# A hybrid attention block on eight cores: the order of keys, gates and values around the attention pairs

### What is the reference?

```
mod = c @ w_ada + b_ada;  sh1, sc1, gt1, sh2, sc2, gt2 = split(mod, 6)
h = rmsnorm(x, g_mix) * (1 + sc1) + sh1
q_sb, k_sb, v_sb, q_fx, k_fx, v_fx, f = split(h @ w_in)       # 8 + 8 heads of 64
log_f = log_sigmoid(f + b_f);  F = cumsum(log_f)
o_sb: z = q.k / 8; w = sigmoid(z) * prod over later keys of (1 - sigmoid(z)); o = w @ v   # strictly causal
o_fx: z = q.k / 8 + F_t - F_s; o = softmax(z) @ v                                         # causal
g_sb, g_fx = split(sigmoid(h @ w_gate + b_gate))
x = x + gt1 * ((g_sb * (o_sb @ w_out_sb) + g_fx * (o_fx @ w_out_fox)) @ w_o)
h = rmsnorm(x, g_mlp) * (1 + sc2) + sh2
x = x + gt2 * (relu(h @ w_ff1 + b_ff1)**2 @ w_ff2 + b_ff2)
out = rmsnorm(x, g_final)
```

### Which lines change?

It reorders the same work. TensorE computes the keys of pair p + 2 between scores(p) and turn_probs(p), both halves; keys(1) stand with the queries ahead of the first scores. Between turn_probs and values of pairs 0, 1, 2, 3 stand g0, g1, the first and the second half of q_fx; the mod sums move to pair 2. Then come the forgetting logits and v_fx in one block of 8, with the queries' turning behind its first. In pair 4 stand keys(6) and the last mod sums, in pair 5 g2 and the first half of g3, in pair 6 keys(7) in two halves; behind scores(7) the second half of g3, out_sb, and out_fox. `ORDER` follows (q_fx and g3 in two pieces of 2 quarters). Late tiles are loaded by ones and twos between quarters until 22 of 32, and the rest behind the forgetting terms' round trip; their steps on VectorE are spread accordingly. PSUM banks of dense products, values, logits and sums change; `k_f` holds three pairs, and the part of pair 7 is loaded in the place of pair 4's after its scores. The diff, cut to its core (of the orders of ScalarE and VectorE only the new lines and the unchanged ones are shown; blank lines are left out):

```diff
-ORDER = (("v_sb", 4), ("k0", 1), ("q_sb", 4), ("g0", 4), ("k1", 1), ("k2", 1), ("k3", 1), ("g1", 4),
-         ("v_fx", 4), ("q_fx", 4), ("k4", 1), ("g2", 4), ("k5", 1), ("k6", 1), ("k7", 1), ("out_sb", 4), ("g3", 4),
-         ("out_fx", 4), ("wo", 8), ("ff1", 32), ("ff2", 32))
+ORDER = (("v_sb", 4), ("k0", 1), ("q_sb", 4), ("k1", 1), ("k2", 1), ("g0", 4), ("k3", 1), ("g1", 4), ("k4", 1),
+         ("q_fx", 2), ("k5", 1), ("q_fx_end", 2), ("v_fx", 4), ("k6", 1), ("g2", 4), ("g3", 2), ("k7", 1), ("g3_end", 2),
+         ("out_sb", 4), ("out_fx", 4), ("wo", 8), ("ff1", 32), ("ff2", 32))
...
+        if name.endswith("_end"):
+            name, j = name[:-4], j + 2
...
-    f_log = at("f_log", R_KF, [HEADS, T], F32)
-    f_abs = at("f_abs", R_KF + 4 * KB, [HEADS, T], F32)
-    f_low = at("f_low", R_G + 4 * KB, [HEADS, T], F32)
-    f_cum = at("f_cum", R_G + 4 * KB, [HEADS, T], F32)
-    f_parts = at("f_parts", R_KF, [HEADS, 3, T], BF16)
-    k_f = at("k_f", R_KF, [6, PAIRS, T], BF16)
+    f_log = at("f_log", R_ATT, [HEADS, T], F32)
+    f_low = at("f_low", R_ATT + 4 * KB, [HEADS, T], F32)
+    f_abs = at("f_abs", R_ATT + 4 * KB, [HEADS, T], F32)
+    f_parts = at("f_parts", R_ATT + 8 * KB, [HEADS, 3, T], BF16)
+    k_f = at("k_f", R_ATT + 6 * KB, [6, PAIRS - 1, T], BF16)
...
-        Q_BANKS = (0, 7)
-        G_BANKS = (1, 7, 7, 7)
-        V_BANKS = (2, 3, 4, 5)
-        F_BANKS = (0, 1)
+        V_BANKS = (4, 5, 6, 4, 5, 6, 2, 3)
+        F_BANKS = (2, 3)
+        SUM_BANK = 0
...
-            for tiles, quarters in ((2, 4), (3, 4), (3, 5), (11, 1), (3, 1), (4, 4), (6, 0)):
+            for tiles, quarters in ((2, 4), (1, 1), (2, 1), (2, 1), (2, 3), (1, 1), (2, 3), (1, 2), (3, 4), (3, 6), (4, 0)):
...
-            sp.dma_start(k_f[:, :, :], fparts_dram.rearrange("(g h) r t -> (h r) g t", h=2)).then_inc(f_loaded, 16)
-            for i in range(i, FIRST["wo"] + 6):
+            turned = fparts_dram.rearrange("(g h) r t -> (h r) g t", h=2)
+            sp.wait_ge(probs_ready, 2 * PAIRS)
+            sp.dma_start(k_f[:, :, :], turned[:, 0:PAIRS - 1, :]).then_inc(f_loaded, 16)
+            load_late(n, 4 * KT)
+            for i in range(i, FIRST["k7"]):
+                load_quarter(i)
+            sp.wait_ge(scores_done, 2 * PAIRS + 2)
+            sp.dma_start(k_f[:, 0, :], turned[:, PAIRS - 1, :]).then_inc(f_loaded, 16)
+            for i in range(FIRST["k7"], FIRST["wo"] + 6):
...
+                    pe.wait_ge(v_fx_copied, 6)
+                if p == 2 * PAIRS - 1:
+                    pe.wait_ge(f_loaded, 32)
...
+            pe.wait_ge(v_sb_copied, TB)
+            own_dense("q_sb")
             pe.wait_ge(shift_copied, 1)
-            own_dense("q_sb", Q_BANKS[0])
-            pe.wait_ge(v_sb_copied, TB)
-            own_dense("g0", G_BANKS[0], 0, 2)
+            keys(1, 0)
             turn_queries(0)
-            own_dense("g0", G_BANKS[0], 2, KT)
-            for p in range(PAIRS - 1):
+            keys(1, 1)
+            for p in range(PAIRS):
                 scores(p)
-                keys(p + 1, 0)
+                if p == PAIRS - 1:
+                    pe.wait_ge(mod_made, 3)
+                keys(p + 2, 0)
+                keys(p + 2, 1)
                 turn_probs(p)
-                if p == 1:
-                    pe.wait_ge(ada_used, 3 * KT)
-                    mod_sums(7, 0, ada_sum[2])
-                keys(p + 1, 1)
-                if p == 1:
+                if p == 0:
+                    own_dense("g0")
+                elif p == 1:
+                    pe.wait_ge(gate_copied, 1)
+                    own_dense("g1")
+                elif p == 2:
+                    pe.wait_ge(k_copied, 7)
                     pe.wait_ge(ada_used, 4 * KT)
-                    mod_sums(7, KT, ada_sum[3]).then_inc(mod_summed, 1)
+                    mod_sums(SUM_BANK, 0, ada_sum[2])
+                    mod_sums(SUM_BANK, KT, ada_sum[3]).then_inc(mod_summed, 1)
+                    pe.wait_ge(gate_copied, 2)
+                    own_dense("q_fx", 0, KT // 2)
+                else:
+                    own_dense("q_fx", KT // 2, KT)
                 values(p)
-            scores(3)
-            pe.wait_ge(mod_made, 3)
-            own_dense("g1", G_BANKS[1])
-            turn_probs(3)
             def fox_values(tb):
-                if tb < 2:
-                    pe.wait_ge(k_copied, 7 + tb)
-                elif tb >= 4:
-                    pe.wait_ge(v_fx_copied, tb - 3)
+                if tb == 2:
+                    pe.wait_ge(o_copied, PAIRS)
+                elif 3 <= tb < 6:
+                    pe.wait_ge(v_fx_copied, tb - 2)
+                elif tb >= 6:
+                    pe.wait_ge(f_act, tb - 5)
+                    pe.wait_ge(f_cum_made, tb - 5)
...
+                pe.wait_ge(k_copied, 9 + hf)
...
-            fox_values(0)
-            values(3)
-            pe.wait_ge(gate_copied, 2)
-            pe.wait_ge(ada_used, 5 * KT)
-            mod_sums(7, 0, ada_sum[2])
-            fox_values(1)
-            pe.wait_ge(ada_used, N_MOD * KT)
-            mod_sums(7, KT, ada_sum[3]).then_inc(mod_summed, 1)
             forget_logits(0)
             forget_logits(1)
-            for tb in range(2, TB):
+            fox_values(0)
+            turn_queries(1)
+            for tb in range(1, TB):
                 fox_values(tb)
-            pe.wait_ge(mod_made, 4)
-            own_dense("q_fx", Q_BANKS[1])
-            pe.wait_ge(f_act, 2)
-            pe.wait_ge(f_cum_made, 2)
-            keys(4, 0)
-            turn_queries(1)
-            keys(4, 1)
-            pe.wait_ge(q_ready, 4)
-            own_dense("g2", G_BANKS[2])
-            pe.wait_ge(v_fx_copied, TB)
-            for p in range(PAIRS, 2 * PAIRS - 1):
-                scores(p)
-                keys(p + 1, 0)
-                turn_probs(p)
-                keys(p + 1, 1)
-                values(p)
-            scores(7)
...
+            def sb_out(kt):
+                if kt == 0:
+                    pe.wait_ge(o_ready, 1)
+                out_tile("out_sb", kt, kt)
             def fox_out(kt):
-                pe.wait_ge(o_ready, 2 + kt)
+                pe.wait_ge(o_ready, (2, 2, 3, 4)[kt])
...
+            scores(4)
+            pe.wait_ge(v_fx_copied, 7)
+            keys(6, 0)
+            turn_probs(4)
+            pe.wait_ge(v_fx_copied, TB)
+            keys(6, 1)
+            pe.wait_ge(k_copied, 11)
+            pe.wait_ge(ada_used, N_MOD * KT)
+            mod_sums(SUM_BANK, 0, ada_sum[2])
+            mod_sums(SUM_BANK, KT, ada_sum[3]).then_inc(mod_summed, 1)
+            values(4)
+            scores(5)
+            own_dense("g2")
+            turn_probs(5)
+            pe.wait_ge(gate_copied, 3)
+            own_dense("g3", 0, KT // 2)
+            values(5)
+            scores(6)
+            pe.wait_ge(mod_made, 4)
+            keys(7, 0)
+            turn_probs(6)
+            keys(7, 1)
+            values(6)
+            scores(7)
+            own_dense("g3", KT // 2, KT)
+            sb_out(0)
+            sb_out(1)
+            sb_out(2)
             turn_probs(7)
-            pe.wait_ge(gate_copied, 3)
-            own_dense("g3", G_BANKS[3])
+            sb_out(3)
+            fox_out(0)
             values(7)
+            fox_out(1)
+            fox_out(2)
+            fox_out(3)
...
             A(table_junk[:, :], eps_col[:, :], ACT.Sigmoid)
+            hi_quarters(8)
             keys_hi(0, 1)
+            hi_quarters(9)
             copy_queries(0)
+            hi_quarters(10)
             queries_hi(0)
+            hi_quarters(11, 12)
             sigmoids(0)
             keys_hi(1, 0)
+            keys_hi(1, 1)
+            hi_quarters(13, 14, 15)
             copy_turned(0)
+            load_gate_bias(1)
+            hi_quarters(16)
             sigmoids(1)
             keys_hi(2, 0)
+            keys_hi(2, 1)
+            hi_quarters(17, 18, 19)
             copy_turned(1)
+            hi_quarters(20, 21)
             sigmoids(2)
             keys_hi(3, 0)
             keys_hi(3, 1)
             act.wait_ge(gate_copied, 2)
             A(gates[:, 0, :], gates[:, 0, :], ACT.Sigmoid).then_inc(gate_on, 1)
             load_gate_bias(2)
+            hi_quarters(22, 23)
+            copy_turned(2)
+            hi_quarters(24, 25)
+            sigmoids(3)
+            keys_hi(4, 0)
+            keys_hi(4, 1)
+            hi_quarters(26)
+            copy_turned(3)
+            hi_quarters(27, 28, 29)
+            copy_queries(1)
             for hf in range(2):
                 act.wait_ge(f_done, hf + 1)
                 A(f_low[:, halves[hf]], ps[32:32 + HEADS, F_BANKS[hf], :], ACT.Copy).then_inc(f_act, 1)
+            queries_hi(1)
+            copy_fox_values(0)
             act.wait_ge(f_cum_made, 2)
             A(f_abs[:, :], f_log[:, :], ACT.Abs).then_inc(f_act, 1)
...
             A(f_abs[:, :], f_abs[:, :], ACT.Exp, scale=-1.0).then_inc(f_act, 1)
             act.wait_ge(f_act, 4)
```

(104 more changed lines are left out.)

165 lines of the change are left out of this document (25 added, 140 removed).

### Where does the old version spend its time?

The page is one execution under the profiler, slowest core; times in us unless marked ns, Lnnn a source line. Parts: engine busy times, 40 slices in busy tenths (PEclk is TensorE's granted clock), DMA queues, the critical chain, the costliest instruction groups (busy, mean ns, idle before and its releaser), DMA issues.

```text
span 526.8 us, 5836 instructions; the slowest of 8 cores (511.9 to 526.8 us)
## 1 busy us (share of the span) xinstructions
PE 469.3 (89%) x2305; PEld 387.9 (74%) x2313; DVE 347.2 (66%) x423; ACT 246.9 (47%) x338; POOL 3.5 (1%) x13
## 2 busy tenths in 40 slices
PE   1789999968994999999998999999978876979995
PEld 1778888856874878785886877877867665857895
DVE  0765979927759377871603546443869769989994
ACT  4088538415351123502423544332776747667672
POOL 1000000000000000000000000000000000000000
PEclk9989998886885688888999999999999897999999
DMA  7996473674953554760018361015999999999971
GB/s 211 294 304 214 112 208 50 172 182 132 261 188 95 200 160 124 237 218 1 0 49 212 118 209 41 7 35 128 299 324 287 309 300 286 313 315 284 317 270 40
DMA packets 49956, 98.85 MB, mean 188 GB/s; under 512 B 4380, under 2 KB 12650, under 8 KB 49930
## 3 DMA queue, kind: packets, MB, share of 16 engines
q1 hardware_dynamic: 48058, 95.08, 60.5%
q10 hardware_dynamic: 1872, 3.41, 2.6%
HBM read 97.90 MB, written 0.57 MB: 187 GB/s over the span
## 4 chain that ended last, share of the span: by engine, by line
PE 58%; DMA 21%; DVE 11%; ACT 4%; SPq 3%; issue 2%; another core or an unknown queue 1%; DVEq 0%; ACTq 0%
PE ps L431 16%; PE ps L433 15%; PE ps L432 15%; DMA w_raw<-w_in 9%; DMA w_raw<-w_ff 6%; DMA w_raw<-w_o 3%; DMA ada_late<-w_ada 3%; DVE w_lo L1251 3%; PE ps L604 3%; PE ps L590 2%; DVE ada_sum L1232 2%; PE ps L447 2%; ACT w_hi L869 2%; DVE surv_late L1412 1%; PE ps L461 1%
## 5 line engine op out<-in xcount | busy, mean ns | idle before, releaser
L869 ACT ACTIVATE w_hi<-w_raw 128x1024 fp32r<-128x1024 f32 x120 | 124.7, 1058 | 109.9 <-DMA w_raw<-w_in 54.7
L1251 DVE TENSOR_TENSOR w_lo<-w_raw,w_hi 128x1024 fp32r<-128x1024 f32 x120 | 142.1, 1220 | 51.1 <-ACT w_hi L869 49.5
L431 PE MATMUL ps<-w_hi,h_hi 128*128 128x512 f32 x192 | 79.1, 412 | 1.4 <-DVE w_lo L1251 1.4
L432 PE MATMUL ps<-w_lo,h_hi 128*128 128x512 f32 x192 | 77.0, 401 | 0.0
L433 PE MATMUL ps<-w_hi,h_lo 128*128 128x512 f32 x192 | 77.0, 401 | 0.0
L431 PE MATMUL ps<-h_hi,w_hi 128*128 128x512 f32 x128 | 55.6, 434 | 1.0 <-DVE w_lo L1251 1.0
L433 PE MATMUL ps<-h_hi,w_lo 128*128 128x512 f32 x128 | 53.5, 418 | 0.0
L432 PE MATMUL ps<-h_lo,w_hi 128*128 128x512 f32 x128 | 53.4, 417 | 0.0
L431 PEld LDWEIGHTS ps<-w_hi,h_hi 128*128 128x128 f32 x192 | 37.5, 195 | 9.8 <-DVE w_lo L1251 2.3
L433 PEld LDWEIGHTS ps<-w_hi,h_lo 128*128 128x128 f32 x192 | 37.5, 195 | 8.2
L1232 DVE SCALAR_TENSOR_TENSOR ada_sum<-ada_late,cols,ada_sum 128x1024 f32<-128x1024 f32 x28 | 35.9, 1283 | 11.5 <-DMA ada_late<-w_ada 9.8
(11 more groups left out here) (204 smaller groups left out, 736.1 us busy)
## 6 DMA issues: line engine op xcount, KB each, us to landing
w_raw<-w_ff SPq DMA_DIRECT2D x64, 512.0 KB, 12.8
ada_late<-w_ada SPq DMA_DIRECT2D x32, 512.0 KB, 5.0
w_raw<-w_in SPq DMA_DIRECT2D x24, 512.0 KB, 7.0
w_raw<-w_gate SPq DMA_DIRECT2D x16, 512.0 KB, 8.4
x_in<-x SPq DMA_DIRECT2D x8, 512.0 KB, 18.2
ada_first<-w_ada SPq DMA_DIRECT2D x8, 512.0 KB, 12.2
ada_ring<-w_ada SPq DMA_DIRECT2D x8, 512.0 KB, 6.5
w_raw<-w_o SPq DMA_DIRECT2D x8, 512.0 KB, 16.0
```

The costliest lines, as they stand in the source:

```text
L431: pe.matmul(dst, a[0], b[0], start=start, stop=False)
L432: pe.matmul(dst, a[0], b[1], start=False, stop=False)
L869: A(w_hi[s][:, :], w_raw[s][:, :], ACT.Copy).then_inc(w_hi_made, 1)
L1251: V.tensor_tensor(w_lo[s][:, :], w_raw[s][:, :], w_hi[s][:, :].bitcast(F32), ALU.subtract).then_inc(w_lo_made, 1)
```

### How long did it take before?

| | us |
|---|---|
| median of 3 timed runs | 531.45 (527.94 to 535.24) |
| the profiled execution | 528.61 |
| its span, first to last instruction, on core 4 | 526.8 |
| spans of all cores | 511.9 to 526.8 |
| PE busy in the span of core 4 | 469.3 |
| DVE busy | 347.2 |
| ACT busy | 246.9 |

### What did the forecast say?

Bound: TensorE's work, waits and clock up to the last keys, then a DMA-paced tail of about 167 us. Keys 17.3 us earlier and tail 3.5 shorter give span 506.0; plus 1.8 and 2.8, 510.6, stated as 509, range 491 to 525.

### What happened to the run time?

Faster: a run takes 6.6% less time than it did.

The changed kernel takes 493.72 us (median of 4 executions, 492.45 to 495.59) against 529.7 us (4 executions, 525.99 to 535.24) for the kernel before on the same chip: ratio 0.9345, 95% interval 0.9269 to 0.9422. The forecast was 509 in a range of 491 to 525; what came lies on its first rival, "the slow clock does not come", 491.

A forecast was written before the change was run, and what follows sets the result against it.

The forecast's parts named there:

- the slow clock does not come: First rival: the lower TensorE clock stays away or ends early, all cores like core 2, 491 us; chance 0.14.
- The bound and the place of the gain: End stands at last keys plus about 167 us of weight loads; last keys come 17.3 us earlier, tail 3.5 us shorter.
- TensorE's work up to the last keys: From g0's start to the last keys: 206 us at full clock before, 209 us with g3's first half moved ahead.
- The 6.71 and the 8.02 us go: TensorE's waits for g0's weights and for pair 1's turned probabilities vanish, with the half clock behind them.
- g0's third quarter: Its low part, made by VectorE about 1.5 us ahead of need, may be late; charged 1 us with pair 2's g1 quarters.
- Late step 19: VectorE blocks about 10 us for a late tile ahead of v_fx's low parts; TensorE loses 1 us, bounds 0 and 8.
- Forgetting chain and nine late tiles: Steps 23 to 31 make pair 4's row maxima 2 to 3 us late; 1.5 us reaches TensorE, bounds 0 and 8.
- the slower rival: Nine late tiles before pair 4's row maximum come one after another, 6.3 us each: 547 us; chance 0.05.
- Pair 5: g3 waits 1 us for g2's copy; k7's late quarter makes the copies of turned probabilities about 1 us late.
- No half clock ahead of the last keys: Sign named beforehand: between 110 us and the last keys no half clock and no PE idle over 2 us.
- The tail 3.5 us shorter: Behind the last keys 76 quarters instead of 78 are to load, 3.5 us less tail.
- The slow clock on the slowest core: Core 4 keeps clock 0.81 until 238 us, last keys at 342.2, span 506.0; forecast chance 0.50.

The follow-up runs named there:

- a_again: The changed kernel once more, unaltered, on another chip: median 510.36 us of 5 executions; 491.36 and 496.33 us in the two where no core had the lower clock.
- t_more_loads: Changed kernel with 8 more loads of 512 KB among the MLP's quarters, into a tile nobody reads: median 521.38 us, cores at full clock 496.1 us.
- a_tile19: Changed kernel with late tiles 19 and 20 ahead of quarters 29 to 31 in SP's queue: median 502.08 us, cores at full clock 483.4 us.
- a_coarse: Changed kernel with SP's late tiles in blocks of 3 and 4 up to pair 0, not ones and twos: median 495.27 us, cores at full clock 485.5 us.
- a_half_cover: Changed kernel with the second half of keys(p + 2) behind turn_probs(p) in pairs 0 to 3: median 524.26 us, cores at full clock 493.3 us.
- a_best: Changed kernel with late tiles 19, 20 ahead of quarters 29 to 31 and tiles 23, 24 ahead of the forgetting parts' wait: median 511.47 us, full clock 480.6.
- a_best_split: a_best with half of pair 2's 32 one-column matmuls moved behind 12 matmuls of q_fx: median 509.64 us, cores at full clock 478.6 us.

### Why was the prediction right, and where it was not?

**The bound and the place of the gain: right.** The time went by the last keys and a tail of 158 to 168 us. The last keys moved by 34.5 us against core 4, the tail by none on the slowest core.

**TensorE's work up to the last keys: right.** Forecast for a core at full clock: 109.8 + 209 + 4.5 = 323.3. Measured 325.0, and the parts can be set side by side. On core 1 q_sb ends, where g0 used to start, at 107.3 us:

```profile
107.29:325.00 217.71, 215.24 (x1057) 173.33 (x1056) 129.33 (x141) 82.84 (x118) 0.00 (x0) 0.97 0.53 150
```

The start was 2.5 us earlier than assumed. Of the 215.2 us of work 13.7 us ran at half clock and cost 6.8, so the work is 208.4 us in units of full clock (209). The waits are 2.5 us (4.5), and the half clock's 6.8 us stood at nothing in the sum. That the total is off by only 1.7 us is luck: the early start and the smaller waits hide the missing term.

**The 6.71 and the 8.02 us go, with their half clocks: right**, but the reasons needed sorting. g0's was SP's order (about 7 us at the end when mended alone). The turning's was not cover alone: alone it gave nothing, in the new order half of it is worth about 8 us. The forecast put "by ones and twos" among the causes; blocks of three and four do as well. The 1 us for g0's third quarter did not appear.

**Late step 19: place right, size small.** VectorE waited 14.45 us (about 10 forecast), TensorE 0.75 to 2.3 us on cores 0 to 4 and nothing on 5 to 7 (1 forecast, bounds 0 and 8). On cores 0 and 1, which waited longest, 3.4 us at half clock follow. Removing it left the way as it was, 213.2 against 213.5 us.

**Forgetting chain and nine late tiles: right.** From the end of the parts (246.0) the steps end at 271.0, 25 us; forecast 26. The row maximum starts right behind them, at 272.20, and the turning of pair 4 waits 4.92, 2.72 and 0.77 us on cores 0, 2 and 4 and not on the others (1.5 forecast, bounds 0 and 8). Nine tiles in 18.5 us are 2.1 us each, so the slower rival (6.3 us a tile, 547) had nothing to stand on. **Pair 5:** 2 us were charged, and the cores viewed show 0 (1.58 us once, on one core of a_again).

**No half clock ahead of the last keys: wrong.** On all 8 cores 6.8 us at half stand behind the 32 one-column matmuls of pair 2, and shorter ones on most cores behind those of pair 4. I had looked only for half clocks behind waits. In the kernel before the same matmuls stood in groups of 16, the last one beside a wait, where the two causes can't be told apart. On core 1 the two rows of sums are followed by 6.8 and 3.4 us at half, which cost 5.1 us; the sum had nothing for them. Two of the signs named beforehand failed with it and with the waits of 2.23, 2.72 and 4.92 us: "no PE idle over 2 us" and "no half clock there".

**The tail 3.5 us shorter: right in the middle, not on the slowest core.** The mark must be the same in both kernels, the first load that k7's weights release. Before, on core 4, that is a g3 quarter, and the first out_fox quarter comes 1.45 us behind it:

```profile
359.54 1.41 SPq L327 DMA_DIRECT2D w_raw<-w_gate  x3
360.99 2.19 SPq L327 DMA_DIRECT2D w_raw<-w_out_fox  x3
```

From there the median tails of the cores at full clock are 166.2 us before and 163.1 after, 3.1 less. Two fewer loads give 2 x 1.4 = 2.8 us by the price that t_more_loads measured. On core 1 the tail did not get shorter (167.7), which by the letter is the sign that was to speak against the forecast ("if the distance from last keys to end grows"); over the cores it spreads from 157.9 to 167.7, so one core does not tell.

**The slow clock on the slowest core: the step that failed.** "Core 4 with the clock as in this execution (0.81 until 238)" set 509 instead of 491: 18.9 us at the last keys. Its own working holds: in a_again, cores with a mean clock of 0.910 to 0.919 ended at 502.5 to 511.1 us; forecast for core 4 was 506. What failed is to carry one execution's clock over to the new kernel as the likeliest case. In the four executions of the comparison no core had it; in three of five of a_again, one pair or more did. The clock changes from one execution of a kernel to the next, and the first rival, at 0.14, was far too low for what came in 6 of 9. That the time still fell near the low end of the range, 493.72 above 491, is that rival and not the forecast's own path.

The rule of the Trainium skill on the limiter ("TensorE: Matmul & The Clock Gate", Part 1) names the die as what goes down together. The cores of a_tile19 (spans and clocks) show pairs instead:

```profile
core 0: 511.3 us, clock 0.907
core 1: 497.3 us, clock 0.921
core 2: 483.2 us, clock 0.976
core 3: 487.4 us, clock 0.970
```

Between 110 and 180 us cores 0 and 1 were granted 0.81, while cores 2 and 3 of the same die were at 1.00 and busy for 69.8 of the 70 us. By that rule all four would have been late; the measurement decides, and here a pair went down alone. Three executions, one each of a_coarse, a_half_cover and t_more_loads, do show all four cores of a die at a mean of 0.80 to 0.82, as the rule has it.

What stays open: what decides whether a pair of cores gets the lower clock. No experiment here moves it at will; a_best and a_best_split, with the least idle TensorE time, had it in all but one execution each, but the kernel before had it in all eleven of its executions on that chip too. Open is also what makes up the half of the 30 us that the two isolated reasons do not.

### What carries over to other kernels?

When work is moved to cover a wait, ask what will be waited for at the place it came from: in the old order the second half of the keys was worth as much behind the turning as ahead. Sort the causes of a gap by mending one at a time in the old kernel: one queue entry was worth about 7 us there. When a total comes out right, set its terms beside the measured ones: here a term of 6.8 us was missing and two others hid it. And forecast from the cores without a disturbance, with the disturbance as a case of its own and a chance read from many executions, not from the core that happened to end last in one.

### What did the runs show of the hardware?

- 32 matmuls of one column in a row (3.6 us at full clock) bring 6.8 us at half clock on 35 of 72 cores, 3.4 us on 27 and none on 10, beginning in the row or right behind it, with no idle time on TensorE; 16, then 12 matmuls of 512 columns, then 16 bring none on any of 16 cores.
- A lower clock comes on pairs of cores (0 and 1, 2 and 3, and so on), at a mean of 0.88 to 0.92 with the new order, and costs a core some 13 to 30 us where it lies ahead of the last keys. In t_more_loads, 0.81 from 383.6 us on cost core 4 nothing to be seen. In one execution each of a_coarse, a_half_cover and t_more_loads all four cores of a die had a mean of 0.80 to 0.82 and ended at 530 to 546 us.
- In a stretch with a DMA share of 0.89 an added load of 512 KB cost 1.4 us, less than the 1.9 us that its bytes take at the stretch's 273 GB/s.
